# Tiles of the normed input 1040 bytes apart in place of 1032

**Trace summary.** One profiled execution on the slowest core, in us unless ns is written; L12 is line 12 of the kernel. 1 busy time (PEld: TensorE's weight loads), 2 busy tenths in 40 slices (PEclk: granted clock), 3 DMA queues, 4 the chain that ended last, 5 costly groups with the idle time before them and its releaser, 6 DMA issues.

```text
span 2906.7 us, 62065 instructions
## 1 busy us (share of the span) xinstructions
PE 2789.1 (96%) x24636; PEld 2707.0 (93%) x24636; DVE 2289.3 (79%) x3726; ACT 1500.2 (52%) x2555; POOL 443.7 (15%) x487
## 2 busy tenths in 40 slices
PE   5999989999999998999999999999999999999998
PEld 5999978999999998789999998899987999999998
DVE  7999766679978786666898898798877889777654
ACT  3435655564454475554545446544776644544642
POOL 0015012010110210200004011201036101102102
PEclk9999999999999999999999999999999999999999
DMA  8996403458968752135797894488421589676453
GB/s 337 348 361 208 150 17 117 142 184 329 357 233 286 237 174 81 66 110 188 263 337 255 304 335 163 146 327 338 161 94 66 181 302 343 225 274 211 137 183 129
DMA packets 173162, 632.28 MB, mean 218 GB/s; under 512 B 19216, under 2 KB 19600, under 8 KB 172560
## 3 DMA queue, kind: packets, MB, share of 16 engines
q1 hardware_dynamic: 124128, 450.82, 43.8%
q10 hardware_dynamic: 48816, 178.41, 17.4%
HBM read 628.10 MB, written 1.05 MB: 216 GB/s over the span
## 4 chain that ended last, share of the span: by engine, by line
PE 82%; DVE 10%; ACT 4%; issue 1%; DMA 1%; POOL 0%; ACTq 0%; DVEq 0%; SPq 0%; POOLq 0%
PE psum L607 24%; PE psum L609 24%; PE psum L608 24%; DVE w_lo L577 3%; DVE qkv L1448 1%; ACT w_hi L565 1%; DVE xl L2730 1%; PE psum L2828 1%; PE psum L2848 1%; PE psum L1829 1%; PE psum L2842 1%; DVE ada_w L650 1%; PE psum L623 1%; DMA raw<-stream_dram 1%; ACT sm L2325 1%
## 5 line engine op out<-in xcount | busy, mean ns | idle before, releaser
L607 PE MATMUL psum<-h_hi,w_hi 128*128 128x256 f32 (+1 forms) x4464 | 1265.1, 283 | 3.8 <-DVE w_lo L577 1.6
L608 PE MATMUL psum<-h_hi,w_lo 128*128 128x256 f32 (+1 forms) x4464 | 1258.5, 282 | 0.0
L609 PE MATMUL psum<-h_lo,w_hi 128*128 128x256 f32 (+1 forms) x4464 | 1256.6, 281 | 0.0
L577 DVE TENSOR_TENSOR w_lo<-raw,w_hi 128x1024 fp32r<-128x1024 f32 x852 | 1072.2, 1262 | 152.3 <-ACT w_hi L565 151.0
L565 ACT ACTIVATE w_hi<-raw 128x1024 fp32r<-128x1024 f32 x852 | 876.1, 1055 | 363.7 <-DMA raw<-stream_dram 181.7
L607 PEld LDWEIGHTS psum<-h_hi,w_hi 128*128 128x128 f32 x4464 | 847.1, 190 | 12.8 <-DVE h_lo L1204 5.2
L609 PEld LDWEIGHTS psum<-h_lo,w_hi 128*128 128x128 f32 x4464 | 845.6, 189 | 0.0
L608 PEld LDWEIGHTS psum<-h_hi,w_lo 128*128 128x128 f32 x4464 | 844.4, 189 | 0.8 <-issue 0.7
L607 PE MATMUL psum<-u_hi,w_hi 128*128 128x256 f32 x1584 | 442.6, 279 | 1.0 <-ACT length L1161 1.0
L609 PE MATMUL psum<-u_lo,w_hi 128*128 128x256 f32 x1584 | 442.4, 279 | 0.0
L608 PE MATMUL psum<-u_hi,w_lo 128*128 128x256 f32 x1584 | 442.4, 279 | 0.0
(11 more groups left out here) (456 smaller groups left out, 3554.9 us busy)
## 6 DMA issues: line engine op xcount, KB each, us to landing
raw<-stream_dram SPq DMA_DIRECT2D x852, 512.0 KB, 4.2
ada_w<-ada_dram ACTq DMA_DIRECT2D x328, 512.0 KB, 5.3
tmp<-c_dram ACTq DMA_DIRECT2D x8, 512.0 KB, 4.1
x<-x_dram SPq DMA_DIRECT2D x1, 1024.0 KB, 10.1
ctx_x<-ctx_dram ACTq DMA_DIRECT2D x1, 1024.0 KB, 4.8
means<-means_dram ACTq DMA_DIRECT2D x1, 1024.0 KB, 5.2
out_dram<-tmp SPq DMA_DIRECT2D x4, 256.0 KB, 2.4
const<-const_dram SPq DMA_DIRECT2D x1, 785.0 KB, 13.4
```

What stands on the lines that cost most here:

```text
L577: p.nc.vector.tensor_tensor(p.w_lo[:, slot].rearrange("p k m -> p (k m)"), p.raw[:, slot], p.w_hi[:, slot].rearrange("p k m -> p (k m)").b ...
L607: mm(out, p.w_hi[:, slot, k], hi, start=start, stop=False, skip_group_check=skip)
L608: mm(out, p.w_lo[:, slot, k], hi, start=False, stop=False, skip_group_check=skip)
L609: return mm(out, p.w_hi[:, slot, k], lo, start=False, stop=stop, skip_group_check=skip)
```

**Old kernel.**

| what | value |
|---|---|
| median of 3 runs (lowest to highest) | 2902.47 us (2901.33 to 2911.04) |
| span of the profiled execution | 2906.7 us |
| TensorE matmul busy | 2789.1 us, 96% |
| VectorE busy | 2289.3 us, 79% |
| ScalarE busy | 1500.2 us, 52% |
| DMA, mean | 218 GB/s |
| chain that ended last, TensorE's share | 82% |

**Task.**

```python
def modulate(x, gain, shift, scale):
    return rms_norm(x, gain) * (1.0 + scale[:, None]) + shift[:, None]

def swiglu(h, w1, w3, w2):
    return (jax.nn.silu(h @ w1) * (h @ w3)) @ w2

# in each layer
h = modulate(x, norm_ffn1[l], sh1, sc1)
x = x + 0.5 * (1.0 + g1)[:, None] * swiglu(h, ffn1_w1[l], ffn1_w3[l], ffn1_w2[l])
```

**Patch.**

`PAD` goes from 2 to 4. The buffers `h_hi`, `h_lo`, `length` and `fold_out` have `TW` = 256 + `PAD` columns to a tile, so that tiles of the normed input start 1040 bytes apart in place of 1032, the shift fills four columns behind each tile, and the opening matmuls and `scaled_out` handle 260 columns in place of 258.

```diff
 HEAD_SPLITS = (9, 11, 13)
-PAD = 2
+PAD = 4
 TW = T + PAD
 SUM_AFTER, ROW_AFTER = 2, 4
```

**Outcome.** About level: a run takes 0.48% more time than it did.

With the change the kernel took 2917.33 us (median of 5 runs, 2917.11 to 2920.30) against 2904.44 us before on the same chip: ratio 1.0048, 95% interval 1.0034 to 1.0062. It became slower by half a per cent, some 13 us.

The account below looks back on a forecast made before the run. The prediction took TensorE, busy throughout up and down stretches, as the bound; added columns cost 0.6 us and wider copies 0.1 us, below 1 us in all, spacing nothing: 2903 us, 8 in 10 between 2845 and 2911 us.

Parts of the forecast that it names:

- the added columns are worth below 1 us: Opening pairs of seven FFNs: 672 matmuls two columns wider, 0.6 us; 28 scaled copies on VectorE, 0.1 us; below 1 us, 0.03%.
- I take the spacing as not the cause, and forecast no change.: TensorE's reading of the normed input: 1032 or 1040 bytes between tiles does not set the pace; within 0.3%: 0.52.
- a difference of 4 ns between two down stretches: Down stretches with tiles 1024 bytes apart: one at 113.4 ns a matmul, another at 117.8, so slowness comes with even spacing too.
- the eight tiles of the normed input, which lie at different offsets, do not differ inside the up stretch: FFN up stretch: tiles at different offsets were said to run alike, a sign that spacing is not the cause.
- it took the slow down stretch, at 117.8 ns, to run at the pace of the normed input: Down stretch after the first FFN's up stretch: 117.8 ns a matmul was called the pace of the normed input.
- The other way that the forecast named: Up stretches: 1040 frees the normed input, 3 x 4464 matmuls gain up to 4.7 ns, 63 us, 2840 us; over 0.3% faster: 0.38.
- the general 0.10: Whole kernel: the chance given to its becoming slower, with no mechanism or size named.

**Why the prediction was wrong.**

**The main cause.** The change made the kernel slower because it moved buffers, not because of the wider spacing or the added columns. Two buffers that grow by 64 bytes push u, the input of the FFNs' second half (the down stretch), and the mixers' tiles y, oa, ob, gy and lat 128 bytes further. With the normed input where the change puts it, TensorE then reads u, y and ob at 117.8 ns from matmul to matmul throughout; before, a third of the u matmuls and about half of y and ob ran at 113.3 ns. With the old spacing and the old columns, and only the addresses of the change, the kernel took 2918.6 us, as the change (2917.3). With the change whole, but that area put back by 128 bytes (by laying one small buffer elsewhere), it took 2900.7 us, ratio 1.0001 to the kernel before. That is not the state before: 98% of u ran at 113.3 ns, more than before, which made up for y, ob and the FFNs' first half (the up stretch, which reads the normed input), all still slow. The weights' buffers lie in front of the normed input and stayed where they were in every run.

**The forecast that the added columns are worth below 1 us was right.** With the wider spacing and the old width of reading the kernel took 2918.5 us; the scaled copies grew by 4 ns each, where 3 were forecast.

**The step that failed: "I take the spacing as not the cause, and forecast no change."** Its first half held: at the addresses of the change the kernel took 2918.6 us with the old spacing and 2918.5 us with the new. The second half does not follow from it. The sum had terms for the two more columns and for the spacing, and none for the places of the buffers behind. The rows had shown a difference of 4 ns between two down stretches that do the same work on the same tiles with the clock at its full level; the forecast used it to clear the spacing of blame and then treated it as a constant of the kernel. It was the term that the change altered: 4752 u matmuls x 1.53 ns = 7.3 us, and 3.6 us on the smaller stretches.

**Two readings behind that step were wrong.** The forecast said that the eight tiles of the normed input, which lie at different offsets, do not differ inside the up stretch. In the trace before they do: from 117.0 to 119.5 ns a matmul, in a fixed pattern, while every three of a quick down stretch takes the same 340 ns. And it took the slow down stretch, at 117.8 ns, to run at the pace of the normed input; from the starts those are two paces, 117.78 and 118.33 ns. So the trace before already held signs that the pace goes with the tile that is read.

**The up stretch did change, from 118.33 to 118.89 ns a matmul, and that was not forecast.** A window of 100 us in it held 848 matmuls before and 843 after; over all 12,720 matmuls on 256 columns of the normed input the mean grew by 0.38 ns, 4.8 us. Here too the places weigh more than the spacing: with the old spacing of 1032, but the second buffer of the normed input 64 bytes further, the window held 841.

**The other way that the forecast named, 63 us to be gained if an odd spacing held the normed input at the slow pace, did not come.** With the tiles 1088 bytes apart and all at multiples of 64 bytes the up stretch held 847 matmuls in the window of 848, and the kernel took 2918.6 us. No run brought the normed input to 113.3 ns. That rival and its large price also drew the range far down, to 2845 us, and its upper end, 2911 us, was no more than the highest time before; the measured time lies 6 us beyond it. A loss through the layout had nothing but the general 0.10.

**What stays open.** Which addresses go together is not found. The two places act together: moving u and its like by 128 bytes cost 0.2% with the normed input at its old place and 0.5% with it at the new one; and u, unmoved, ran at 118.7 or 119.9 ns as the normed input began at a multiple of 64 bytes or 32 bytes before it. Place alone does not settle the pace: in the fifth FFN of the kernel before u ran at 113.3 ns until four other matmuls came in between, and at 117.8 ns after them; in the change with u put back it went the other way, from 117.8 to 113.3. And with every address of the change, but 258 columns read, gy ran at 117.8 ns throughout, where 68% of it was quick in the change. That a stretch takes over a state from what ran before it, and keeps it until it is interrupted, fits all of this; it is not shown, and no run tried why. Which of the tiles in the moved area matter was not separated either, and each kernel was traced once, so whether the same stretches are quick in every execution is not known. The Trainium skill's page "SBUF — State Buffer" (Who interferes with whom) gives TensorE one read port for the moving operand and an independent one for the weights, and has only the port pair of VectorE and GpSimd contend. That section names nothing by which the pace would depend on where a tile lies. The traces here show 113.3 to 120.0 ns for the same 256 columns at a granted clock of 1.00, and the measurement decides.

**What to carry to other kernels.**

Where TensorE sets the time, read its pace as matmuls started in a window, for each operand and each stretch, and not as the duration of one: a difference of 4% hardly showed in a duration, and in no wait or clock. A change of a buffer's size is also a change of the place of everything behind it; before a loss or gain of half a per cent is put down to what the change does, run it once with the old code at the new addresses and once with the new code at the old ones. When a layout is free to choose, a few places of the streamed operands are worth trying by measurement: here 128 bytes moved the time by half a per cent.

**What was not expected of the hardware.**

The same matmul (256 columns, weights loaded anew for each) ran at several steady paces at the full granted clock: 113.33 ns (272 cycles at 2.4 GHz), 117.78, 118.66 and 120.00 (288 cycles) for the evenly spaced tiles, and 118.33, 118.89 and 119.17 in the up stretches of the normed input; in each kernel all nine up stretches had the same value within some 0.02 ns. A down stretch that is not interrupted kept its pace, after its first few matmuls, through all of its up to 176 threes, and the same stretch of two FFNs can have different ones in one execution. In the one down stretch that is interrupted the pace changed at an interruption in four of the eight traces: at four other matmuls, twice from 113.3 to 117.8 ns and once from 117.8 to 113.3, and at a wait of 2.4 us from 120.0 to 118.7.
